# The first input quarter in two transfers, the latent gate's transposes four at a time in wider turns, and memory attention with two heads per visit

## The chip, the cores and the metric

The program runs on one core of one Trainium2 chip. The metric is the device time of one execution in microseconds (us), lower is better. All inputs lie in device memory at the start and the output lies there at the end.

## What is computed

The reference chains two transformer blocks on an input of 256 rows and 2048 columns in float32. The part around the change, cut down:

```python
def second_block(x, ...):
    h = rms_norm(x, norm_g)
    proj = h @ w_in                    # also mem_q, mem_z, g_mem, mla_z, g_mla ...
    mla_y = mla_attention(c_q, c_kv, ...)              # 16 heads of 128
    o_mla = (mla_y * silu(mla_z)) @ w_mla_out
    mem_y = memory_attention(mem_q, mem, ...)          # 4 heads of 256, 256 memory rows
    o_mem = (mem_y * silu(mem_z)) @ w_mem_out
    merged = sigmoid(g_conv) * o_conv + sigmoid(g_mla) * o_mla + sigmoid(g_mem) * o_mem
    return x + merged @ w_o

def memory_attention(q_raw, mem, ...):
    q = rms_norm(q_raw.reshape(b, s, 4, 256), qn_g)
    sc = einsum("bqhd,bmhd->bhqm", q, k) * 256 ** -0.5
    p = softmax(sc, axis=-1)
    return einsum("bhqm,bmhd->bqhd", p, v)
```

The first block (sliding window attention, gated linear attention, a feed-forward part with 5632 hidden columns) comes before it and reads the input x through a norm.

## The kernel before

**Granules.** All weights stream once through the core. A piece of two k-tiles by 512 columns (512 KB, a "granule") is loaded by SyncE's queue into one of 8 buffers `raw`. ScalarE copies it to a rounded format (`w_hi`, L1112), VectorE computes what the rounding left (`w_lo`, L1520), and TensorE does 12 matmuls of 512 columns with it (L483 to L485: hi by hi, hi by lo, lo by hi) into an accumulator. There are 4 pairs of `w_hi` and `w_lo` (`SPL`), so ScalarE may split granule n only when TensorE has finished granule n-4 (`w_used`), and TensorE starts a granule when its `w_lo` is done (`lo_done`). A chunk is the 8 (or 4) granules of one product of 512 columns.

**Units.** Everything else on TensorE is a "unit": a group of transposes or small matmuls into one of four PSUM banks. `unit_src` says that its input lies ready, `unit_done` that it is filled, `unit_free` that its bank was read. Two ring counters walk on all engines alike. Afterwards the activations that were turned are split as the weights are: ScalarE writes `x_hi` (`split_unit`, L1124), VectorE `x_lo` (`low_part`, L1614), where VectorE first asks ScalarE for each (`ask_high`, L1603).

**Background.** Where TensorE would wait between the units of an attention part, the code puts granules of following chunks. `background(...)` names the chunks, and `back(k)` does k granules on TensorE. On ScalarE and VectorE `W.back(k)` splits as many granules as bring them 4 ahead of the place where TensorE stands before these k, and after it the lead is what is left:

```python
n = min(SPL - self.lead, self.most)
...
self.ahead(n)
while self.finished:
    self.take(self.finished.pop(0))
self.most -= n
self.lead += n - k
```

A chunk that is finished is taken (`take`) in the next `W.back` or in `W.back_end`; for a gate chunk that is a tanh by ScalarE in two instructions (L1158). `W.back_end` takes what is finished and then splits on until 4 granules of the next chunk are done. Each engine runs its own stream in the order written; nothing is reordered at run time.

**Memory attention** (`for h2 in range(2)`) does two heads in each of two passes. In a pass TensorE does the chunks `ez` and `eq`, and then two `ge` chunks (16 granules, here g0 to g15) in the background of the heads. Before, each head has five visits: turn the query (`turn_pair`), scores (L843), turn the probabilities, values (L860), turn the result, with `back` of 3 at the start and of 2, 2, 1, 1 and 1 or 0 after the visits. The first pass is followed by the `ez` chunk of the second, and the second by `mem_out`; their granules are z0, z1, ... here.

**The latent gate** turns the 2048 columns of the gated latent attention in eight units of four transposes among the granules of the `gm` chunks.

**The start**: SyncE issues the first quarter of x (512 columns, `x_quarter(0)`, 512 KB) ahead of granule 0. TensorE turns the norm's gains (16 rows from ScalarE's queue), turns the quarter in two units, does 16 transposes of the identity, and then granule 0, which needs the first unit split and `w_lo` of granule 0.

## Time and profile before

| | before |
|---|---|
| time, median of 3 runs | 2531.14 us (2531.11 to 2531.54) |
| time of the profiled execution | 2530.99 us |
| its span, first to last instruction | 2529.2 us |
| TensorE busy | 2517.1 us, 11622 matmuls |
| VectorE busy | 1545.0 us |
| ScalarE busy | 1134.5 us |
| mean granted TensorE clock | 0.999 |
| HBM traffic | 459.90 MB read, 183 GB/s over the span |

The profiled execution took 1.8 us more than its span, and its time lies 0.15 us below the median. A matmul's bar in the trace is longer than the step to the next one, as matmuls are pipelined: what a matmul costs is read from the start of one to the start of the next.

### The profile page before, as it was taken

The numbers are of one execution on the slowest core, as the hardware profiler recorded it, in microseconds if no ns is written. First come the engines' busy times: TensorE is split into PE (matmuls) and PEld (weight loads), VectorE is DVE, ScalarE is ACT, GpSimd is POOL, SyncE is SP. The second block draws the span as 40 slices with busy tenths as digits, with TensorE's granted clock in tenths as the row PEclk, the third lists the DMA queues.
The fourth block names the chain that finished last, engine by engine and source line by source line (L and its number), as shares of the span: only waits on it lengthen the run. The fifth ranks groups of instructions, "written<-read, shape, count | busy, mean of one in ns | idle before, by whom it ended". The sixth has DMA issues, their size and how long they took to land. (4 is left out here: it accounts for less than half of the span.)

```text
span 2529.2 us, 30214 instructions
## 1 busy us (share of the span) xinstructions
PE 2517.1 (100%) x11622; PEld 2078.1 (82%) x11622; DVE 1545.0 (61%) x2115; ACT 1134.5 (45%) x1441; POOL 0.2 (0%) x4
## 2 busy tenths in 40 slices
PE   9999999999999999999999999999999999999999
PEld 7777778888888888888888888888888888888887
DVE  6666664466556555557556765567557757664554
ACT  5444434444444444443545454434435555544443
POOL 0000000000000000000000000000000000000000
PEclk9999999999999999999999999999999999999999
DMA  9655456566666666655556555565665455556554
GB/s 272 209 167 159 134 165 193 191 213 190 190 183 186 187 191 192 188 187 188 194 195 205 184 183 175 166 185 186 190 188 175 155 171 176 157 182 182 186 190 135
DMA packets 234795, 464.34 MB, mean 184 GB/s; under 512 B 19290, under 2 KB 26112, under 8 KB 234272
## 3 DMA queue, kind: packets, MB, share of 16 engines
q1 hardware_dynamic: 233440, 458.37, 58.2%
q10 hardware_dynamic: 1216, 4.07, 0.5%
q8 instruction: 92, 1.51, 0.2%
q14 instruction: 47, 0.39, 0.0%
HBM read 459.90 MB, written 2.49 MB: 183 GB/s over the span
## 5 line engine op out<-in xcount | busy, mean ns | idle before, releaser
L1520 DVE TENSOR_TENSOR w_lo<-raw,w_hi 128x1024 fp32r<-128x1024 f32 x864 | 1040.8, 1219 | 799.7 <-ACT w_hi L1112 783.2
L1112 ACT ACTIVATE w_hi<-raw 128x1024 fp32r<-128x1024 f32 x864 | 905.1, 1056 | 1132.9 <-PE acc L485 1025.8
L483 PE MATMUL acc<-w_hi,x_hi_A 128*128 128x512 f32 x1880 | 744.6, 396 | 1.6 <-DVE w_lo L1520 1.6
L485 PE MATMUL acc<-w_hi,x_lo_A 128*128 128x512 f32 x1880 | 733.5, 390 | 0.0
L484 PE MATMUL acc<-w_lo,x_hi_A 128*128 128x512 f32 x1880 | 732.7, 390 | 0.0
L483 PE MATMUL acc<-w_hi,x_hi_B 128*128 128x512 f32 (+1 forms) x1216 | 473.2, 389 | 0.0
L485 PE MATMUL acc<-w_hi,x_lo_B 128*128 128x512 f32 (+1 forms) x1216 | 470.2, 387 | 0.0
L484 PE MATMUL acc<-w_lo,x_hi_B 128*128 128x512 f32 (+1 forms) x1216 | 469.8, 386 | 0.0
L483 PEld LDWEIGHTS acc<-w_hi,x_hi_A 128*128 128x128 f32 x1880 | 353.3, 188 | 84.5 <-issue 11.3
L485 PEld LDWEIGHTS acc<-w_hi,x_lo_A 128*128 128x128 f32 x1880 | 353.2, 188 | 74.8
L484 PEld LDWEIGHTS acc<-w_lo,x_hi_A 128*128 128x128 f32 x1880 | 353.6, 188 | 71.0 <-issue 0.5
L483 PEld LDWEIGHTS acc<-w_hi,x_hi_B 128*128 128x128 f32 x1216 | 228.4, 188 | 45.2 <-issue 1.4
L485 PEld LDWEIGHTS acc<-w_hi,x_lo_B 128*128 128x128 f32 x1216 | 228.2, 188 | 45.1
L484 PEld LDWEIGHTS acc<-w_lo,x_hi_B 128*128 128x128 f32 x1216 | 228.4, 188 | 44.0
L784 PE MATMUL acc<-w_hi,x_hi_B 128*128 128x512 f32 x176 | 68.7, 390 | 0.0
L786 PE MATMUL acc<-w_hi,x_lo_B 128*128 128x512 f32 x176 | 68.5, 389 | 0.0
L785 PE MATMUL acc<-w_lo,x_hi_B 128*128 128x512 f32 x176 | 68.5, 389 | 0.0
L784 PE MATMUL banks<-w_hi,x_hi_B 128*128 128x512 f32 x176 | 68.5, 389 | 0.0
L785 PE MATMUL banks<-w_lo,x_hi_B 128*128 128x512 f32 x176 | 68.5, 389 | 0.0
L786 PE MATMUL banks<-w_hi,x_lo_B 128*128 128x512 f32 x176 | 68.5, 389 | 0.0
L2183 DVE TENSOR_TENSOR x_lo_B<-arena,x_hi_B 128x256 fp32r<-128x256 f32 x88 | 31.5, 420 | 12.9 <-ACT x_hi_B L1342 12.8
L786 PEld LDWEIGHTS acc<-w_hi,x_lo_B 128*128 128x128 f32 x176 | 33.0, 188 | 6.9
(268 smaller groups left out, 1277.9 us busy)
## 6 DMA issues: line engine op xcount, KB each, us to landing
raw<-in_w_in_dram SPq DMA_DIRECT2D x376, 512.0 KB, 3.9
raw<-in_w_ffn_gate_dram SPq DMA_DIRECT2D x88, 512.0 KB, 3.9
raw<-in_w_ffn_up_dram SPq DMA_DIRECT2D x88, 512.0 KB, 4.3
raw<-in_w_ffn_down_dram SPq DMA_DIRECT2D x88, 512.0 KB, 4.4
raw<-in_w_out_dram SPq DMA_DIRECT2D x32, 512.0 KB, 4.5
raw<-in_w_mem_kv_dram SPq DMA_DIRECT2D x32, 512.0 KB, 4.4
raw<-in_w_mla_out_dram SPq DMA_DIRECT2D x32, 512.0 KB, 4.4
raw<-in_w_o_dram SPq DMA_DIRECT2D x32, 512.0 KB, 4.6
```

Source lines behind the costliest of these rows:

```text
L483: mm(o, xh, hi[:, k, :], start=(kt == first_k), stop=False)
L484: mm(o, xh, lo[:, k, :], start=False, stop=False)
L485: last = mm(o, xl, hi[:, k, :], start=False, stop=(kt == (last_k or c.kts) - 1))
L784: mm(o[q][t], xh, hi, start=first, stop=False)
L785: mm(o[q][t], xh, lo, start=False, stop=False)
L786: ins = mm(o[q][t], xl, hi, start=False, stop=last)
L1112: ins = act.activation(w_hi[:, s, 0:n], raw[:, r, 0:n], ACT.Copy)
L1520: ins = dve.tensor_tensor(w_lo[:, s, 0:n], raw[:, r, 0:n], w_hi32[:, s, 0:n], ALU.subtract)
L2183: ins = TT(XL["B"][:, b + k, :], ffT[:, o + k, :], XH["B"][:, b + k, :].bitcast(F32), ALU.subtract)
```

## The change

The first quarter of x is loaded as two eighths of 256 columns, one before and one after granule 0, each with a semaphore of its own (`x_first`), and each of the two units of the first turn waits for its own eighth. In the latent gate two units (eight transposes) are done in each of four turns, with two `back` calls between the turns (`GM_BACK` is now pairs). In memory attention the two heads of a pass are done together: five visits of two units each, with 4, 3, 3, 3 and 3 granules ahead of them (`MEM_BACK`); `eqT`, `mem_scores` and `mem_probs` have two buffers, and VectorE's small steps for two heads are one instruction.

```diff
...
-GM_FIRST, GM_BACK = 3, (3, 3, 3, 3, 3, 2, 2, 2)
+GM_FIRST, GM_BACK = 3, ((3, 3), (3, 3), (3, 2), (2, 2))
...
-        mem_scores, mem_probs = area(38, 2), area(40, 2)
+        mem_scores, mem_probs = (area(38, 2), area(2, 2)), (area(40, 2), area(42, 2))
...
+        MEM_BACK = 4, 3, 3, 3, 3
...
-        eqT = area(36, 2).rearrange("p (k s) -> p k s", k=2)
+        eqT = tuple(area(kb_, 2).rearrange("p (k s) -> p k s", k=2) for kb_ in (36, 0))
...
-            x_quarter(0)
+            def x_eighth(k):
+                o = slice(k * CW // 2, (k + 1) * CW // 2)
+                sp.dma_start(xres[:, :, o], ap["x"].rearrange("(t p) n -> p t n", p=P)[:, :, o]).then_inc(x_first[k], 16)
+
+            x_eighth(0)
             G = Count()
             for name, n, chunks in SEG:
                 def granule(dst_size, src, shape):
@@ -430,6 +436,8 @@
                     dst = raw[:, s, 0:dst_size].rearrange("p (k n) -> p k n", k=shape)
                     sp.dma_start(dst, src).then_inc(landed[s], 16)
                     G.n += 1
+                    if G.i is None and G.n == 1:
+                        x_eighth(1)
                     if G.i is None and G.n in (2, 4, 6):
                         x_quarter(G.n // 2)
...
-            turn_x(0)
+            for p in range(2):
+                pe.wait_ge(x_first[p], 16)
+                unit(turn_from(cols(xres, 0), p * 256))
...
-                back(3)
-                for hh in range(2):
-                    h = 2 * h2 + hh
+                back(MEM_BACK[0])
+                heads = (2 * h2, 2 * h2 + 1)
+                for _ in heads:
                     unit(turn_pair)
-                    back(2)
-
-                    def fill(bk, s, h=h):
+                back(MEM_BACK[1])
+                pe.wait_ge(unit_free, U.at())
+                for hh, h in enumerate(heads):
+                    def fill(bk, s, h=h, hh=hh):
                         for t in range(T):
                             for k in range(2):
-                                last = mm(bk[:, t * 256:(t + 1) * 256], eqT[:, k, t * P:(t + 1) * P], memkT[:, (h + 2) % EH, k, :],
+                                last = mm(bk[:, t * 256:(t + 1) * 256], eqT[hh][:, k, t * P:(t + 1) * P], memkT[:, (h + 2) % EH, k, :],
                                           start=(k == 0), stop=(k == 1))
                         return last
-                    pe.wait_ge(unit_free, U.at())
                     unit(fill)
-                    back(2)
-
-                    def fill(bk, s):
-                        for k in range(4):
-                            last = tr(bk[:, k * P:(k + 1) * P], mem_scores[:, k * P:(k + 1) * P])
-                        return last
-                    unit(fill)
-                    back(1)
-
-                    def fill(bk, s, h=h):
+                back(MEM_BACK[2])
+                for hh in range(2):
+                    unit(lambda bk, s, hh=hh: turn_four(bk, mem_scores[hh]))
+                back(MEM_BACK[3])
+                for hh, h in enumerate(heads):
+                    def fill(bk, s, h=h, hh=hh):
                         for t in range(T):
                             for k in range(2):
-                                last = mm(bk[:, t * 256:(t + 1) * 256], mem_probs[:, (2 * t + k) * P:(2 * t + k + 1) * P],
+                                last = mm(bk[:, t * 256:(t + 1) * 256], mem_probs[hh][:, (2 * t + k) * P:(2 * t + k + 1) * P],
                                           memv[:, k, h * ED:(h + 1) * ED], start=(k == 0), stop=(k == 1))
                         return last
                     unit(fill)
-                    back(1)
+                back(MEM_BACK[4])
+                for _ in heads:
                     unit(turn_pair)
-                    back(1 - hh)
...
-            for p in range(KT // 2):
-                unit(turn_from(cols(silz, p // 2), (p % 2) * 256))
-                back(GM_BACK[p])
+            for j in range(KT // 4):
+                turn_quarter(cols(silz, j))
+                for k in GM_BACK[j]:
+                    back(k)
...
+            for k in range(2):
+                act.wait_ge(x_first[k], 16)
...
-                W.back(3)
+                W.back(MEM_BACK[0])
+                W.back(MEM_BACK[1])
                 for hh in range(2):
-                    W.back(2)
                     act.wait_ge(unit_done, W.U.at(1))
                     for k in range(2):
                         g = GCOL["mem_qn_g_2"] + k
-                        ins = act.activation(eqT[:, k, :], W.bank()[:, k * S:(k + 1) * S], ACT.Copy, scale=gcol[:, g:g + 1])
+                        ins = act.activation(eqT[hh][:, k, :], W.bank()[:, k * S:(k + 1) * S], ACT.Copy, scale=gcol[:, g:g + 1])
                     ins.then_inc(unit_free, 1)
                     skip_units(1)
-                    W.back(2)
+                W.back(MEM_BACK[2])
+                for hh in range(2):
                     act.wait_ge(act_req, W.R.at(1))
                     for t in range(T):
-                        o = slice(t * 256, (t + 1) * 256)
-                        ins = act.activation(mem_scores[:, o], W.bank()[:, o], ACT.Exp, scale=float(ED) ** -0.5,
-                                             bias=sm[:, 16 + t:17 + t], accum_out=sm[:, 24 + t:25 + t])
+                        o, k = slice(t * 256, (t + 1) * 256), 2 * hh + t
+                        ins = act.activation(mem_scores[hh][:, o], W.bank()[:, o], ACT.Exp, scale=float(ED) ** -0.5,
+                                             bias=sm[:, 16 + k:17 + k], accum_out=sm[:, 24 + k:25 + k])
                     ins.then_inc(act_done, 1)
                     W.R.next()
-                    W.back(1)
-                    W.back(1)
-                    W.back(1 - hh)
-                    skip_units(3)
+                    skip_units(1)
+                W.back(MEM_BACK[3])
+                W.back(MEM_BACK[4])
+                skip_units(4)
+                for hh in range(2):
                     split_unit("B", 8 + 4 * h2 + 2 * hh)
                 W.back_end()
...
             W.back(GM_FIRST)
-            for p in range(KT // 2):
-                W.back(GM_BACK[p])
-                split_unit("B", 2 * p)
+            for j in range(KT // 4):
+                for k in GM_BACK[j]:
+                    W.back(k)
+                for p in range(2):
+                    split_unit("B", 4 * j + 2 * p)
...
-                    ins = TT(stage[:, W.U.slot(4, 5 * hh), :].rearrange("p (t n) -> p t n", t=T), a[:, :, hh * ED:(hh + 1) * ED],
+                    ins = TT(stage[:, W.U.slot(4, hh), :].rearrange("p (t n) -> p t n", t=T), a[:, :, hh * ED:(hh + 1) * ED],
...
+                dve.sem_inc(unit_src, 1)
+                SRC.n += 1
                 W.background(2)
-                W.back(3)
+                W.back(MEM_BACK[0])
+                W.back(MEM_BACK[1])
+                dve.sem_inc(unit_src, 2)
+                SRC.n += 2
+                W.U.next(2)
+                W.back(MEM_BACK[2])
                 for hh in range(2):
-                    if hh:
-                        dve.sem_inc(unit_src, 1)
-                        SRC.n += 1
-                    W.back(2)
-                    dve.sem_inc(unit_src, 1)
-                    SRC.n += 1
-                    W.U.next()
-                    W.back(2)
-                    dve.wait_ge(unit_done, W.U.at(1))
-                    dve.tensor_reduce(sm[:, 16:18], W.bank().rearrange("p (t k) -> p t k", t=T), AX.X, ALU.max, negate=True).then_inc(step, 1)
+                    dve.wait_ge(unit_done, W.U.at(1 + hh))
+                    most = sm[:, 16 + 2 * hh:18 + 2 * hh]
+                    dve.tensor_reduce(most, W.bank(hh).rearrange("p (t k) -> p t k", t=T), AX.X, ALU.max, negate=True).then_inc(step, 1)
                     dve.wait_ge(step, V.next())
-                    TS(sm[:, 16:18], sm[:, 16:18], float(ED) ** -0.5, None, ALU.mult).then_inc(act_req, 1)
+                    TS(most, most, float(ED) ** -0.5, None, ALU.mult).then_inc(act_req, 1)
                     dve.wait_ge(act_req, REQ.next())
+                for hh in range(2):
                     dve.wait_ge(act_done, W.R.next())
                     dve.sem_inc(unit_free, 1)
                     W.U.next()
                     dve.sem_inc(unit_src, 1)
                     SRC.n += 1
-                    dve.reciprocal(sm[:, 24:26], sm[:, 24:26]).then_inc(step, 1)
-                    dve.wait_ge(step, V.next())
-                    TT(sm[:, 24:26], sm[:, 24:26], r_two, ALU.mult).then_inc(step, 1)
-                    dve.wait_ge(step, V.next())
+                dve.reciprocal(sm[:, 24:28], sm[:, 24:28]).then_inc(step, 1)
+                dve.wait_ge(step, V.next())
+                both = sm[:, 24:28].rearrange("p (h t) -> p h t", h=2)
+                TT(both, both, r_two.unsqueeze(1).to_broadcast([P, 2, T]), ALU.mult).then_inc(step, 1)
+                dve.wait_ge(step, V.next())
+                for hh in range(2):
                     dve.wait_ge(unit_done, W.U.at(1))
-                    CP(mem_probs, W.bank()).then_inc(unit_free, 1)
+                    CP(mem_probs[hh], W.bank()).then_inc(unit_free, 1)
                     dve.wait_ge(unit_free, W.U.next())
                     dve.sem_inc(unit_src, 1)
                     SRC.n += 1
-                    W.back(1)
+                W.back(MEM_BACK[3])
+                for hh in range(2):
                     dve.wait_ge(unit_done, W.U.at(1))
-                    b = W.bank()
-                    ns = stage[:, W.U.slot(4, 1), :].rearrange("p (t n) -> p t n", t=T)
+                    ns = stage[:, W.U.slot(4, 2), :].rearrange("p (t n) -> p t n", t=T)
                     for t in range(T):
-                        ins = STT(ns[:, t, :], b[:, t * 256:(t + 1) * 256], sm[:, 24 + t:25 + t], ezs[:, t, hh * ED:(hh + 1) * ED],
+                        k = 24 + 2 * hh + t
+                        ins = STT(ns[:, t, :], W.bank()[:, t * 256:(t + 1) * 256], sm[:, k:k + 1], ezs[:, t, hh * ED:(hh + 1) * ED],
                                   ALU.mult, ALU.mult)
                     ins.then_inc(unit_free, 1)
                     dve.wait_ge(unit_free, W.U.next())
                     dve.sem_inc(unit_src, 1)
                     SRC.n += 1
-                    W.back(1)
-                    W.back(1 - hh)
+                W.back(MEM_BACK[4])
+                for hh in range(2):
                     low_part("B", 8 + 4 * h2 + 2 * hh)
                 W.back_end()
...
```

What stands on ScalarE at the end of the first pass of memory attention, behind the exponentials of the scores. `landedN` is the semaphore of raw buffer N, which tells the granules apart: landed7 is g14 in both, landed0 g15, landed1 z0, landed2 z1, landed3 z2, landed4 z3. Before:

```order
L1392 ACTIVATE arena,sm<-banks,sm 128x256
L1112 ACTIVATE w_hi<-raw 128x1024 [waits w_used,landed1]
L1112 ACTIVATE w_hi<-raw 128x1024 [waits w_used,landed2]
L1112 ACTIVATE w_hi<-raw 128x1024 [waits w_used,landed3]
L1112 ACTIVATE w_hi<-raw 128x1024 [waits w_used,landed4]
L1158 ACTIVATE arena<-acc1,sm 128x512 [waits w_used]
L1158 ACTIVATE arena<-acc1,sm 128x512
L1124 ACTIVATE x_hi_B<-banks 128x512 [waits act_req,unit_done]
L1112 ACTIVATE w_hi<-raw 128x1024 [waits w_used,landed5]
```

The same place in the changed kernel, where the tanh is L1165, the split of a weight L1119 and that of an activation L1131:

```order
L1119 ACTIVATE w_hi<-raw 128x1024 [waits w_used,landed6]
L1165 ACTIVATE arena<-acc0,sm 128x512 [waits w_used]
L1165 ACTIVATE arena<-acc0,sm 128x512
L1119 ACTIVATE w_hi<-raw 128x1024 [waits w_used,landed7]
L1119 ACTIVATE w_hi<-raw 128x1024 [waits w_used,landed0]
L1119 ACTIVATE w_hi<-raw 128x1024 [waits w_used,landed1]
L1131 ACTIVATE x_hi_B<-banks 128x512 [waits act_req,unit_done] x2
L1165 ACTIVATE arena<-acc1,sm 128x512 [waits w_used]
L1165 ACTIVATE arena<-acc1,sm 128x512
L1119 ACTIVATE w_hi<-raw 128x1024 [waits w_used,landed2]
L1119 ACTIVATE w_hi<-raw 128x1024 [waits w_used,landed3]
```

Before, z0 to z3 are split ahead of the last activation split; now z0 alone is, and z1 stands behind two activation splits and the tanh of the last `ge` chunk.

VectorE at its place between the scores and the end of the first pass, in the changed kernel (L2350 copies turned probabilities, L2360 scales the values of a head, L1533 is `w_lo`, L1627 is `x_lo`):

```order
L2350 COPY arena<-banks 128x512 [waits unit_done,step]
L2350 COPY arena<-banks 128x512 [waits unit_free,unit_done]
L1533 TENSOR_TENSOR w_lo<-raw,w_hi 128x1024 [waits unit_free,hi_done]
L1533 TENSOR_TENSOR w_lo<-raw,w_hi 128x1024 [waits hi_done] x2
L2360 SCALAR_TENSOR_TENSOR stage<-banks,sm,arena 128x256 [waits unit_done]
L2360 SCALAR_TENSOR_TENSOR stage<-banks,sm,arena 128x256
L2360 SCALAR_TENSOR_TENSOR stage<-banks,sm,arena 128x256 [waits unit_free,unit_done]
L1627 TENSOR_TENSOR x_lo_B<-banks,x_hi_B 128x512 [waits act_done,unit_done]
L1627 TENSOR_TENSOR x_lo_B<-banks,x_hi_B 128x512 [waits unit_free,act_done,unit_done]
```

Both copies, and later both heads' scalings, now stand ahead of the next `w_lo`; before, one of each did (L2334 and L2343).

## Rows read from the trace of the kernel before

**Rows 1.** The page's busy times: us, share of the span, count.

```profile
PE 2517.1 (100%) x11622; PEld 2078.1 (82%) x11622; DVE 1545.0 (61%) x2115; ACT 1134.5 (45%) x1441; POOL 0.2 (0%) x4
```

**Rows 2.** Waits of TensorE: total us, times, longest.

```profile
PE acc L483 <- DVE w_lo L1520: 1.6, 4, 0.6
```

**Rows 3.** Timeline of TensorE around one gate unit: start, us, instruction.

```profile
2262.12 0.39 PE L485 MATMUL acc<-w_hi,x_lo_A 128*128 128x512 f32 x1
...
2264.84 0.39 PE L485 MATMUL acc<-w_hi,x_lo_A 128*128 128x512 f32 x1
2265.07 0.60 PE L566 MATMUL banks<-cst,arena 128*128 128x128 f32 x4
...
2268.05 0.39 PE L485 MATMUL acc<-w_hi,x_lo_A 128*128 128x512 f32 x1
```

**Rows 4.** The same around a turn of eight transposes.

```profile
2374.79 0.39 PE L485 MATMUL acc<-w_hi,x_lo_B 128*128 128x512 f32 x1
...
2378.40 0.39 PE L485 MATMUL acc<-w_hi,x_lo_B 128*128 128x512 f32 x1
```

**Rows 5.** TensorE at the end of the first memory pass.

```profile
1546.83 0.60 PE L566 MATMUL banks<-cst,stage 128*128 128x128 f32 x4
...
1550.02 0.39 PE L483 MATMUL acc<-w_hi,x_hi_A 128*128 128x512 f32 x1
```

**Rows 6.** ScalarE there; in brackets its idle time and what ended it.

```profile
1548.05 1.25 ACT L1158 ACTIVATE arena<-acc,sm 128x512 f32<-128x512 f32 x2
1549.19 0.60 ACT L1124 ACTIVATE x_hi_B<-banks 128x512 fp32r<-128x512 f32 x1
1550.28 1.06 ACT L1112 ACTIVATE w_hi<-raw 128x1024 fp32r<-128x1024 f32 x1 [0.49 <-PE acc L485]
```

**Rows 7.** VectorE in the first memory pass.

```profile
1515.76 0.69 DVE L2334 COPY arena<-banks 128x512 f32<-128x512 f32 x1 [2.88 <-PE banks L566]
1516.60 2.36 DVE L1520 TENSOR_TENSOR w_lo<-raw,w_hi 128x1024 fp32r<-128x1024 f32 x2
...
1520.17 0.88 DVE L2343 SCALAR_TENSOR_TENSOR stage<-banks,sm,arena 128x256 f32<-128x256 f32 x2 [1.21 <-PE banks L860]
...
1549.90 0.69 DVE L1614 TENSOR_TENSOR x_lo_B<-banks,x_hi_B 128x512 fp32r<-128x512 f32 x1 [0.49 <-ACT x_hi_B L1124]
```

**Rows 8.** TensorE: the units that these VectorE rows read.

```profile
1515.05 0.60 PE L566 MATMUL banks<-cst,arena 128*128 128x128 f32 x4
...
1518.24 1.89 PE L860 MATMUL banks<-arena 128*128 128x256 f32 x8
```

**Rows 9.** ScalarE: two activation splits in a row, each asked for by VectorE.

```profile
1725.49 0.84 ACT L1127 ACTIVATE x_hi_B<-banks,gcol 128x256 fp32r<-128x256 f32 x2 [5.34 <-DVEq L1603]
1727.47 0.84 ACT L1127 ACTIVATE x_hi_B<-banks,gcol 128x256 fp32r<-128x256 f32 x2 [1.14 <-DVEq L1603]
```

**Rows 10.** TensorE in the gated linear attention.

```profile
279.17 1.95 PE L700 MATMUL banks<-cst,arena 128*128 128x2 f32 x16 [0.25 <-DVEq L1978]
...
282.36 0.63 PE L485 MATMUL acc<-w_hi,x_lo_A 128*128 128x512 f32 x1
282.79 0.63 PE L483 MATMUL acc<-w_hi,x_hi_A 128*128 128x512 f32 x1
```

**Rows 11.** Windows: stretch, busy us of PE, PEld, DVE, ACT, POOL; granted clock, DMA share, GB/s.

```profile
6.00:10.00 4.00, 4.00 (x25) 3.92 (x24) 2.08 (x4) 3.21 (x6) 0.00 (x0) 1.00 1.04 401
58.00:66.00 8.00, 8.00 (x39) 6.70 (x38) 6.78 (x11) 2.91 (x3) 0.00 (x0) 1.00 1.14 140
...
282.00:285.40 3.40, 3.40 (x10) 2.64 (x9) 2.24 (x2) 0.00 (x0) 0.00 (x0) 0.50 0.55 157
```

**Rows 12.** Timeline of the first microseconds, all three engines.

```profile
5.79 1.97 PE L566 MATMUL banks<-cst,xres 128*128 128x128 f32 x8
6.79 1.06 ACT L1112 ACTIVATE w_hi<-raw 128x1024 fp32r<-128x1024 f32 x1 [3.61 <-DMA raw<-in_w_in_dram]
7.55 2.61 PE L566 MATMUL acc<-cst 128*128 128x128 f32 x16
9.02 0.87 DVE L1619 SCALAR_TENSOR_TENSOR x_lo_A<-banks,gcol,x_hi_A 128x256 fp32r<-128x256 f32 x2
10.00 0.50 PE L483 MATMUL acc<-w_hi,x_hi_A 128*128 128x512 f32 x1
```

9 lines of the change are left out of this document (6 added, 3 removed).

## The prediction

> **What bounds the kernel now.** First the page's busy times: TensorE is busy for 2517.1 of 2529.2 us, the other two engines for 61% and 45% [rows 1]. The next question is whether TensorE waits anywhere: after the start, its longest list entry is 1.6 us in four waits for `w_lo` [rows 2]. So TensorE's own stream is the time. It can shrink only where a unit costs less or at the start, and it grows by every wait for a granule. The last view to read is therefore the order on ScalarE and VectorE, which feed it, with the durations of the timeline. A granule is 12 steps of 0.227 us: 2264.84 - 2262.12 = 2.72 us for 12 [rows 3].
>
> **What wider turns save.** From the last matmul ahead of a turn of four transposes to the twelfth behind it there are 12 steps and 3.21 us: the turn costs 3.21 - 2.72 = 0.49 us [rows 3]. A turn of eight costs 3.61 - 2.72 = 0.89 us [rows 4]. Two fours cost 0.98, so each joining saves 0.09 us. The gate joins four pairs: 0.36 us. Memory attention joins five pairs of units in each of two passes; two of the five are small matmuls, for which no joined pair stands in the trace. The bounds are nothing and the 0.49 - 4 x 0.10 = 0.09 us of the transposes; I take the latter, since the cost is that of leaving and entering the stream of granules: 10 x 0.09 = 0.9 us. Together 1.3 us, with 0.8 as the other end. The number of transposes, matmuls and splits is the same. VectorE's joined small steps save it some tenths of a us, worth nothing while it isn't waited for.
>
> **The gate on the other engines.** The two activation splits now stand behind two `W.back`. With a lead of 1 to 2 granules before the second, it brings 4 ahead, and TensorE then has at least two granules (5.4 us) while ScalarE spends two times 0.60 us and VectorE two times 0.69 [rows 6, 7]. The first `back` of each pair stands ahead of the splits as before. Nothing waits; cost 0.
>
> **Memory attention: the lead.** By the rule `lead += n - k`, the old list (3, then 2, 2, 1, 1, 1, 2, 2, 1, 1, 0) ends with a lead of 4: z0 to z3 of the next chunk are split before the last activation split, as ScalarE's order shows. The new list (4, 3, 3, 3, 3) ends with 4 - 3 = 1: z0 alone. Behind it ScalarE now has two activation splits, the second of which must be asked for by VectorE after its first `x_lo`, then the tanh of the last `ge` chunk, and only then `w_hi` of z1. TensorE needs z1 one granule after the last turn. Let S be the start of that turn's transposes.
>
> When TensorE needs z1: before, with four transposes, the thirteenth matmul behind them starts at 1550.02 - 1546.83 = 3.19 us [rows 5]. With eight it is 0.89 - 0.49 = 0.40 later: S + 3.6.
>
> When z1 is ready: an engine that waits for the first unit of a turn starts at 1515.76 - 1515.05 = 0.71 after S [rows 7, 8]. ScalarE's first split runs from 0.71. Where two splits follow each other by request, the second starts 1.98 us after the first, of which 0.84 is the split and 0.87 an `x_lo` in two parts [rows 9, 12]; 0.27 is left for the handovers. Here split and `x_lo` are 0.60 and 0.69 [rows 6, 7], so the second starts at 0.71 + 0.60 + 0.69 + 0.27 = 2.27. The tanh starts some 0.09 before its end, at 2.78, and the next instruction starts 1549.19 - 1548.05 = 1.14 behind it, at 3.92 [rows 6]. `w_hi` takes 1.06, to 4.98 [rows 6], `w_lo` starts at once and takes 1.2 (2.36 for two) [rows 7]: 6.2, and some hundredths later TensorE can go on, at S + 6.3. TensorE stands still for 6.3 - 3.6 = 2.7 us, in each of the two passes (behind the second it is the second granule of `mem_out`): 5.4 us. Its cover before was the lead of 4, 8.2 us of granules. z2 follows 1.2 us behind z1 and TensorE needs 2.7 for z1, so nothing stacks up behind it.
>
> **Two thinner places.** After the turn of the probabilities VectorE copies both heads before the next `w_lo`: first copy at S + 0.71, 0.69 long, then 0.15 until the next (1516.60 - 1516.45), again 0.69 and 0.15, then 1.2 [rows 7]: S + 3.6, just when TensorE needs it (lead 1, eight transposes). After the values the second head's scaling starts one unit (1.75 us) behind the first: 1520.17 - 1518.24 + 1.75 + 0.88 + 0.15 + 1.2 = 5.9 us [rows 7, 8], where TensorE needs it after two units of 1.75 less a step and a granule, at about 6.1. Bounds 0 and 0.3 us each time; I take 0.1 in all.
>
> **What a stop does to the clock.** This case has one place where TensorE does next to nothing: 16 matmuls of 2 columns over 1.95 us with a short wait ahead of them. Right behind it matmuls start 0.43 us apart instead of 0.227, and the stretch from 282.0 to 285.4 has a granted clock of 0.50, the lower of the two levels (1.2 GHz) [rows 10, 11]. That costs 8 x 0.2 = 1.6 us. A stop of 2.7 us is a longer lapse than that one, so I expect the same behind most of them, at 1.2 to 1.6 us (less when the low stretch begins while TensorE still stands): 1.4 each, 2.8 for two.
>
> The Trainium skill (TensorE: Matmul & The Clock Gate, "HAM oscillation") sets the bar higher: the stream that it shows losing its clock stands in waits of some 3 to 5 us. By that bar neither stop would cost more than itself. The trace disagrees, since a lapse of about 2 us did it.
>
> **The start.** Now the first matmul starts at 10.00, when the 16 transposes of the identity end and VectorE's first `x_lo` (9.02 + 0.87) is done; the two are within 0.1 us [rows 12]. The eighth lets granule 0 land some 0.6 us earlier (half of 512 KB at 401 GB/s [rows 11]), which moves `w_hi` (6.79), `w_lo` and `x_lo`. TensorE's stream doesn't move with it: turn, second turn, 16 transposes are in order, and the second turn now waits for an eighth that lands behind granule 0, about when that landed before, at 6.8, or a few tenths later as its runs are half as long. The eight transposes of now run from 5.79 at 0.21 us each [rows 12], so the first four end at 6.6 and TensorE waits 0.2 to 0.5 us. While the clock is low the lost time is small in transposes at the fast level: I take +0.1 us. The other bound: the nearest rows with 1 KB runs, the copies of the bias table, move 140 GB/s with the DMA engines full [rows 11]; an eighth then takes 1.9 us, granule 0 lands 0.6 later instead of earlier, and the second turn starts near 9.2 instead of 6.6. That would cost up to 3.5 us.
>
> The Trainium skill speaks against splitting (DMA: Bandwidth & Descriptors, "Bandwidth"): its rule is to batch to 1 MiB. Its table gives 138 GB/s at 64 KB and 341 at 1 MB, so an estimate in between for 256 KB would make the two eighths some 0.7 us longer; the sum would be +0.5 instead of +0.1. The queue here holds several loads back to back at 401 GB/s, which is why I don't take that.
>
> **Sum** against the profiled execution's 2530.99 us (span and 1.8 around it): +5.4 +2.8 -1.3 +0.1 +0.1 = +7.1, so 2538.1; against the median, 0.15 higher, 2538.2. I say 2538.2.
>
> **Rivals.** A measurement of this kernel can tell 0.2% (5.1 us) from no change.
> 1. *Forecast*: both stops, and a low clock behind at least one: +5.7 to +7.5. For it: the written order and a low stretch behind a shorter lapse. Chance 0.66.
> 2. *Stops without a low clock*, as by the skill's bar: 5.4 - 1.1 = +4.3 us, 2535.4. Against it: rows 10. Chance 0.17, of which 0.03 above the line.
> 3. *Not slower*: the lead suffices. This is one mechanism: z1 is needed at S + 3.6 and is ready before, which holds only if the second split, the tanh and `w_hi` z1 lose 2.7 us between them, for instance because the splits run ahead of the last turn. Then only the saving is left: 2531.1 - 1.1 = 2530.0. Against it: both splits wait for `unit_done` of that turn. Chance 0.08.
> 4. *The start turns bad*: 1 KB runs like those of the bias copies, or the wait between the turns keeps the clock low longer: +2 to +3.5 on top of the forecast, 2540 to 2541.7. For it: the row of 140 GB/s; against it: those copies are read back from rows that overlap. Chance 0.09.
>
> **Numbers.** 2538.2; the range must reach down to case 2 and up into case 4: 2534.9 to 2541.2, with 0.08 below and a few hundredths above. Slower 0.66 + 0.09 + 0.03 = 0.78; within 0.2% 0.14 + 0.06 = 0.20; faster 0.02, for a case that I don't see.
>
> **What would show it.** In the profile after: `PE acc <- DVE w_lo` among TensorE's waits with about 5.4 us and a longest of 2.7, both one granule behind the last turn of a pass, with ScalarE's two splits and tanh in front of that `w_hi`; a granted clock of 0.5 in a stretch behind one or both; eight-transpose turns in the gate at 0.89 us; the first matmul still at 10.0 to 10.2. The forecast is wrong if the stops are absent or under 2 us, if the clock holds, or if the start moves by more than half a us.

## The result and the profile after

The changed kernel takes 2538.11 us (median of 10 runs, 2536.09 to 2539.45), the kernel before in the same session 2531.59 us (10 runs, 2531.11 to 2531.86). The ratio is 1.0026, with a 95% interval of 1.0018 to 1.0035: slower by some 6.5 us. The profiled execution of the changed kernel took 2538.93 us, with a span of 2537.1 us, 7.9 us more than the span of 2529.2 before.

The page's busy times of the changed kernel (compare [rows 1]):

```profile
PE 2519.1 (99%) x11622; PEld 2079.1 (82%) x11622; DVE 1544.2 (61%) x2111; ACT 1133.5 (45%) x1441; POOL 0.2 (0%) x4
```

The work is the same, with the same count of matmuls. TensorE is busy for 2.0 us more while the span is 7.9 us longer, so most of the difference is waiting. The waits of TensorE in the changed kernel (total us, times, longest), which answer to [rows 2]:

```profile
PE acc L491 <- DVE w_lo L1533: 6.6, 6, 2.5
PE banks L574 <- DMA arena<-in_norm_mix_g_dram: 4.6, 1, 4.6
PE banks L574 <- DMA xres<-in_x_dram: 1.6, 1, 1.6
```

Before, 1.6 us in four waits stood for `w_lo`. Now there are six waits and 6.6 us: two new ones of 2.5 us. And there is a new wait of 1.6 us for x. TensorE around the first new wait, at the end of the first memory pass (compare [rows 5]):

```profile
1547.44 1.03 PE L574 MATMUL banks<-cst,stage 128*128 128x128 f32 x8
1548.23 0.48 PE L491 MATMUL acc<-w_hi,x_hi_A 128*128 128x512 f32 x1
...
1550.82 0.39 PE L493 MATMUL acc<-w_hi,x_lo_A 128*128 128x512 f32 x1
1553.71 0.50 PE L491 MATMUL acc<-w_hi,x_hi_A 128*128 128x512 f32 x1 [2.50 <-DVE w_lo L1533]
1554.05 0.40 PE L492 MATMUL acc<-w_lo,x_hi_A 128*128 128x512 f32 x1
```

One granule behind the turn the next matmul comes 2.89 us later instead of 0.23: 2.66 us lost. The page's 2.50 is the idle time that is left when the bar of the last matmul is taken off, as bars overlap the steps. The first step behind the stop is 0.34, another 0.11. ScalarE there (compare [rows 6]):

```profile
1548.07 0.60 ACT L1131 ACTIVATE x_hi_B<-banks 128x512 fp32r<-128x512 f32 x1 [10.95 <-PE banks L574]
1549.62 0.60 ACT L1131 ACTIVATE x_hi_B<-banks 128x512 fp32r<-128x512 f32 x1 [0.95 <-DVEq L1616]
1550.12 1.26 ACT L1165 ACTIVATE arena<-acc,sm 128x512 f32<-128x512 f32 x2
1551.26 3.90 ACT L1119 ACTIVATE w_hi<-raw 128x1024 fp32r<-128x1024 f32 x4
```

And VectorE (compare [rows 7]):

```profile
1548.78 0.69 DVE L1627 TENSOR_TENSOR x_lo_B<-banks,x_hi_B 128x512 fp32r<-128x512 f32 x1 [4.80 <-ACT x_hi_B L1131]
1550.33 0.69 DVE L1627 TENSOR_TENSOR x_lo_B<-banks,x_hi_B 128x512 fp32r<-128x512 f32 x1 [0.86 <-ACT x_hi_B L1131]
1552.43 4.63 DVE L1533 TENSOR_TENSOR w_lo<-raw,w_hi 128x1024 fp32r<-128x1024 f32 x4 [1.41 <-ACT w_hi L1119]
```

This is a chain in which each engine waits for the other: turn, split, `x_lo`, split, tanh, `w_hi` of z1, `w_lo` of z1. ScalarE idles for 10.95 us ahead of it, because z0 was the last granule that it might split before the activations; the time to do z1 was there, and the order didn't use it. The second pass ends alike, and there the clock falls as well:

```profile
1653.43 0.50 PE L491 MATMUL acc<-w_hi,x_hi_B 128*128 128x512 f32 x1 [2.47 <-DVE w_lo L1533]
...
1654.23 0.48 PE L491 MATMUL acc<-w_hi,x_hi_B 128*128 128x512 f32 x1
1654.51 0.63 PE L492 MATMUL acc<-w_lo,x_hi_B 128*128 128x512 f32 x1
1654.94 0.63 PE L493 MATMUL acc<-w_hi,x_lo_B 128*128 128x512 f32 x1
...
1657.50 0.53 PE L493 MATMUL acc<-w_hi,x_lo_B 128*128 128x512 f32 x1
1657.87 0.40 PE L491 MATMUL acc<-w_hi,x_hi_B 128*128 128x512 f32 x1
```

From 1654.23 to 1657.87 nine steps take 3.64 us, where 9 x 0.227 = 2.04 would do: 1.60 us lost. Three windows of the changed kernel, the gated linear attention and the first microseconds behind each stop (the number ahead of the DMA share is the granted clock; compare [rows 11]):

```profile
282.00:286.00 4.00, 4.00 (x24) 3.28 (x23) 3.38 (x4) 0.40 (x2) 0.00 (x0) 1.00 0.54 166
1552.00:1556.00 4.00, 2.29 (x10) 1.89 (x11) 3.57 (x4) 3.16 (x4) 0.00 (x0) 1.00 0.29 55
1654.00:1658.00 4.00, 4.00 (x12) 3.13 (x11) 2.77 (x3) 0.88 (x1) 0.00 (x0) 0.57 0.80 244
```

There is one low stretch, behind the second stop. Behind the first the clock stays at 2.4 GHz. And in the gated linear attention, where the kernel before ran at 0.50 [rows 11], it now stays up: the low stretch that the forecast took as its model isn't in this profile. At the start TensorE does this (compare [rows 12]):

```profile
4.76 1.11 PE L574 MATMUL banks<-cst,xres 128*128 128x128 f32 x4
7.52 1.11 PE L574 MATMUL banks<-cst,xres 128*128 128x128 f32 x4 [1.65 <-DMA xres<-in_x_dram]
8.43 3.62 PE L574 MATMUL acc<-cst 128*128 128x128 f32 x16
11.70 0.78 PE L491 MATMUL acc<-w_hi,x_hi_A 128*128 128x512 f32 x1
```

The second eighth landed at 7.5, so the transposes of the identity begin 0.88 us later than before, and they take 3.27 us until the first matmul instead of 2.45, as all of them run at the low level: the trace's record of the clock has it rise at 12.57 us, before at 8.97. (The windows' column of the granted clock leaves out what lies ahead of this rise, which is why it can show 1.00 there.) The first matmul starts 1.70 us late. Nor did granule 0 gain: ScalarE's first `w_hi` starts at 6.80, before at 6.79. How much of this is the kernel's and how much this one execution's, experiment 11 tells.

**Where the 7.9 us are.** Two places cut the span: the short matmuls of the gated linear attention [rows 10], which start at 281.31 instead of 279.17, and the turn that follows them in the same part, at 286.50 instead of 285.35. So the start lost 2.1 us, the low stretch that isn't there gave back 1.0, and from that turn to the end it is 2250.6 us instead of 2243.9, +6.7. In that are two stops, of 2.66 and 2.63, two steps of restart of 0.11 and 0.10 and one low stretch of 1.6, together 7.1; what is left, -0.4, is what the wider turns save, with everything small.

### The profile page after: what moved, and what is told of

The parts are those of the page before. It is cut to its first block and busy times, and to the rows that moved or that the text cites. A ratio compares the mean times of both kernels' runs of the same rounds, so it can differ in the third digit from the quotient of the medians.

```text
span 2537.1 us, 30206 instructions
## 1 busy us (share of the span) xinstructions
PE 2519.1 (99%) x11622; PEld 2079.1 (82%) x11622; DVE 1544.2 (61%) x2111; ACT 1133.5 (45%) x1441; POOL 0.2 (0%) x4
## 3 DMA queue, kind: packets, MB, share of 16 engines
q8 instruction: 92, 1.51, 0.2%
## 5 line engine op out<-in xcount | busy, mean ns | idle before, releaser
L1533 DVE TENSOR_TENSOR w_lo<-raw,w_hi 128x1024 fp32r<-128x1024 f32 x864 | 1039.9, 1219 | 788.2 <-ACT w_hi L1119 771.5
L1119 ACT ACTIVATE w_hi<-raw 128x1024 fp32r<-128x1024 f32 x864 | 904.4, 1055 | 1118.7 <-PE acc L493 1011.0
L493 PEld LDWEIGHTS acc<-w_hi,x_lo_B 128*128 128x128 f32 x1216 | 228.6, 188 | 45.5
L794 PEld LDWEIGHTS banks<-w_hi,x_hi_B 128*128 128x128 f32 x176 | 33.0, 188 | 6.9
```

The costliest lines, as they stand in the source:

```text
L493: last = mm(o, xl, hi[:, k, :], start=False, stop=(kt == (last_k or c.kts) - 1))
L794: mm(o[q][t], xh, hi, start=first, stop=False)
L1119: ins = act.activation(w_hi[:, s, 0:n], raw[:, r, 0:n], ACT.Copy)
L1533: ins = dve.tensor_tensor(w_lo[:, s, 0:n], raw[:, r, 0:n], w_hi32[:, s, 0:n], ALU.subtract)
```

## Experiments

The kernels that were compared with each other ran on the same chip. "Before" in the measurements is the median of the kernel before in the same session. Three edits apply the three parts of the change alone: the lists and the visits of memory attention (its diff is the memory part of the diff above), the loads of the first quarter, and the turns of the gate.

**1. Memory attention alone.**

> Before plus the two-head visits of memory attention alone. If the two stops for w_lo of the second granule (z1) behind each pass are the loss: two waits of about 2.5 us at VectorE's w_lo, +5.3 us for them, -0.8 us for the joined units, and up to 1.6 us for each low-clock stretch that follows a stop; the low stretch of the gated linear attention (279 to 285 us) stays as before. So +4.5 to +7.7 us, middle +6. If instead the loss of the changed kernel sits mostly at the start, this kernel is within 2 us of before.

Measured: 2538.21 us (9 runs, 2536.50 to 2538.76), before 2531.42; ratio 1.0025, 95% 1.0015 to 1.0035. Its waits of TensorE and two windows, the one behind the first stop and the one behind the second:

```profile
PE acc L484 <- DVE w_lo L1519: 6.6, 6, 2.5
```

```profile
1552.00:1556.00 4.00, 4.00 (x11) 3.13 (x12) 3.27 (x3) 1.36 (x2) 0.00 (x0) 0.57 0.72 219
1654.00:1658.00 4.00, 4.00 (x19) 3.29 (x19) 3.15 (x4) 1.76 (x2) 0.00 (x0) 1.00 0.75 231
```

The same six waits, the same 2.5 us, and all of the slowdown: the memory part is the cause. There is again one low stretch, but this time behind the first stop. The low stretch of the gated linear attention, which was expected to stay, isn't there.

**2. The whole change, with the lead restored.** An empty `W.back(0)` on ScalarE and VectorE brings them 4 ahead before the last activation splits; TensorE looks for the split activations one granule earlier, which this needs.

```diff
                 W.back(MEM_BACK[4])
+                W.back(0)
...
-                        if g == c.grans - 1:
+                        if g == c.grans - 2:
                             pe.wait_ge(x_split, XS.n)
```

> The changed kernel with one W.back(0) more on ScalarE and VectorE behind the last back of a pass, so that z1 to z3 are split ahead of the last activation splits as before; TensorE's matmuls and their order are those of the changed kernel (its wait for the split activations in mem_out stands one granule earlier, which that order needs). If the lead is the cause: no wait at z1, 5.3 us and the low clock behind the stops are gone, and it lies within 1.5 us of before. If the joined copies and scalings on VectorE or the joined small matmuls are the cause, the waits stay or move and it stays 4 us or more above before.

Measured: 2530.79 us (11 runs, 2530.31 to 2531.51), ratio to before 0.9998 (0.9989 to 1.0007), against 1.0026 for the change. Its waits of TensorE:

```profile
PE acc L491 <- DVE w_lo L1534: 1.6, 4, 0.6
```

Both stops are gone, the list is that of [rows 2] again, and with them all 6.5 us. All other parts of the change are still in this kernel. ScalarE's order shows where the tanh went:

```profile
1546.80 1.06 ACT L1119 ACTIVATE w_hi<-raw 128x1024 fp32r<-128x1024 f32 x1 [1.66 <-PE acc L493]
1547.76 1.25 ACT L1165 ACTIVATE arena<-acc,sm 128x512 f32<-128x512 f32 x2
1548.91 0.59 ACT L1131 ACTIVATE x_hi_B<-banks 128x512 fp32r<-128x512 f32 x1
```

The same split, the same tanh, the same two activation splits, only with granules ahead of them: the lead is what was missing, not the work. The clock was at 1.00 throughout, and no low stretch stood anywhere.

**3. and 4. The start alone and the gate alone.**

> Before plus the first quarter in two transfers alone. If the start costs what the changed kernel's profile shows, the second turn waits for its eighth until about 7.5 us, the first matmul comes at about 11.7 instead of 10.0 and this kernel is about 2 us slower up to the first granules; in all +2 us, or +1 us if the low-clock stretch at 282 us goes as it did in the changed kernel's profile. If the transfer is hidden by the identity transposes, as the prediction had it, +0.1 us.

> Before plus the wider turns of the latent gate alone. Four joinings at 0.05 to 0.09 us: -0.2 to -0.36 us, and no wait of TensorE in the gate. The rival, that both splits behind two backs are late, would show waits of TensorE for w_lo or for a bank there, and a time above before.

Measured: start alone 2531.31 us (11 runs), ratio 0.9999 (0.9990 to 1.0008); gate alone 2531.34 us (11 runs), ratio 0.9999 (0.9990 to 1.0008). TensorE at the start of the first of them:

```profile
5.57 1.11 PE L573 MATMUL banks<-cst,xres 128*128 128x128 f32 x4
7.60 1.11 PE L573 MATMUL banks<-cst,xres 128*128 128x128 f32 x4 [0.91 <-DMA xres<-in_x_dram]
8.51 3.07 PE L573 MATMUL acc<-cst 128*128 128x128 f32 x16
11.33 0.48 PE L490 MATMUL acc<-w_hi,x_hi_A 128*128 128x512 f32 x1
```

The second turn starts at 7.6 here too. The first matmul is 1.33 us late, the short matmuls of the gated linear attention stand at 280.56 (+1.39), but its turn stands only 0.40 later than before (285.75), since the low stretch of before isn't there. The span is 0.5 us longer. Neither expectation of the slower case, +2 or +1 us, came out in the medians, which differ by 0.1 us. The gate alone has its low stretch at 282.5 as before and a span of 2529.3, so nothing was saved that could be measured. From the first gate turn to the end (2265.36 to 2529.3, before 2265.07 to 2529.2) it takes 263.94 us instead of 264.13: 0.2 us where 0.36 was forecast.

**5. Gate and memory attention with the lead restored**, the start as before.

> The version that the runs so far point to: the gate's wider turns and memory attention two heads per visit with the lead of before restored, the start as before. If the lead was the only loss and joining saves 0.05 to 0.09 us each, -0.8 to -1.2 us against before, no wait of TensorE above 0.6 us behind the start. If the joined scalings hide another wait, it lies at or above before.

Measured: 2531.00 us (11 runs), ratio 0.9998 (0.9989 to 1.0007), waits for `w_lo` 1.6 us in four. From the turn in the gated linear attention (285.62) to the end of the span (2529.1) it takes 2243.5 us, 0.4 less than before. That is what all the joinings bring once the stops are gone. Experiments 2 and 9, which have all joinings and no stops as well, take 2243.4 and 2243.3 us for the same part.

**6. The lead restored by the list**, with memory attention alone changed.

```diff
-        MEM_BACK = 4, 3, 3, 3, 3
+        MEM_BACK = 4, 4, 3, 3, 2
```

> The two-head visits alone with granules 4, 4, 3, 3, 2 ahead of the visits in place of 4, 3, 3, 3, 3: the lead behind a pass is 2 instead of 1, all else as in the run with the visits alone. By the chain S + 6.3 us, TensorE needs the third granule at S + 3.6 + 2.7 = 6.3, so a stop of 0 to 0.3 us in place of 2.5, no low clock behind it, and a time within 1 us of before. If the stop is not a matter of the lead but of the last activation splits as such, it stays at 2.5 us.

Measured: 2531.04 us (11 runs, 2530.62 to 2532.07), ratio 0.9999 (0.9990 to 1.0008). Its waits of TensorE:

```profile
PE acc L484 <- DVE w_lo L1519: 1.6, 4, 0.6
```

With 2 granules behind the last visit instead of 3, `lead += n - k` ends at 4 - 2 = 2, z1 is split ahead of the activations, and TensorE has two granules to do meanwhile. One granule moved in a table of five numbers takes away both stops. It is the second, independent way to the same end as experiment 2.

**7. Both eighths ahead of granule 0**, with the start alone changed.

```diff
             x_eighth(0)
+            x_eighth(1)
...
-                    if G.i is None and G.n == 1:
-                        x_eighth(1)
```

> Before plus the quarter in two transfers, both ahead of granule 0. If the second turn's wait (until 7.5 us) comes from its place behind granule 0, it is gone or under 0.3 us here, granule 0 lands at 6.8 us or some tenths later, and the first matmul comes at 10.0 to 10.5. If 1 KB runs are slow in themselves, granule 0 lands beyond 7.3 us and the first matmul beyond 10.8.

**8. The identity's transposes between the two turns**, with the start alone changed.

```diff
-            for p in range(2):
-                pe.wait_ge(x_first[p], 16)
-                unit(turn_from(cols(xres, 0), p * 256))
+            pe.wait_ge(x_first[0], 16)
+            unit(turn_from(cols(xres, 0), 0))
             c = next_one("qa")
             for _ in range(16):
                 tr(acc[1][:, 0, 0:P], ident)
+            pe.wait_ge(x_first[1], 16)
+            unit(turn_from(cols(xres, 0), 256))
```

> Before plus the quarter in two transfers as in the changed kernel, with the 16 transposes of the identity between the two turns, so that TensorE has work while the second eighth lands. If the late start of that kernel comes from TensorE standing still there (fewer transposes done, the clock rising later), the clock rises by 9 to 10 us and the first matmul comes at 10.0 to 10.3. If the rise of the clock is set by something else, it comes as late as in the run with the transfers alone (10.9 us).

Measured: experiment 7, 2530.74 us (11 runs), ratio 0.9998 (0.9989 to 1.0007), span 2528.6; experiment 8, 2530.63 us (11 runs), ratio 0.9997 (0.9988 to 1.0006), span 2527.8. TensorE at the start of 7:

```profile
4.51 1.97 PE L572 MATMUL banks<-cst,xres 128*128 128x128 f32 x8
6.28 2.44 PE L572 MATMUL acc<-cst 128*128 128x128 f32 x16
10.19 0.50 PE L489 MATMUL acc<-w_hi,x_hi_A 128*128 128x512 f32 x1 [1.48 <-DVEq L1536]
```

And of 8:

```profile
4.84 1.11 PE L573 MATMUL banks<-cst,xres 128*128 128x128 f32 x4
5.75 3.49 PE L573 MATMUL acc<-cst 128*128 128x128 f32 x16
9.08 0.60 PE L573 MATMUL banks<-cst,xres 128*128 128x128 f32 x4
9.43 0.48 PE L490 MATMUL acc<-w_hi,x_hi_A 128*128 128x512 f32 x1
```

With both eighths first there is no wait between the turns. TensorE is done early, but then waits for VectorE, and the first matmul stands at 10.19, where it stood before (10.00): granule 0 is behind 512 KB of x, as in the kernel before. With the transposes of the identity in the gap, the wait for the second eighth is covered, the clock rises at 8.98 and the first matmul stands at 9.43 (9.94 in experiment 9, with the rise at 10.19). With the same loads and the old order it stands between 10.96 and 11.70 in four profiles (experiment 11). So the start's late matmul goes with the wait between the turns and the work queued behind it, not with the loads as such. In time neither differs from before beyond the interval.

**9. All three parts, the lead restored, and the identity between the turns.**

> All three parts of the change with both repairs: the lead restored behind each memory pass, and the identity transposes between the two turns of the first quarter. If the parts add: first matmul at 9.4 to 9.6 us (-0.5), joinings -0.8 to -1.2, so 1.3 to 1.7 us below before (2529.8), up to 1 us less where the low stretch of the gated linear attention is absent. If the parts cancel through the clock, it lies within 0.5 us of before.

Measured: 2529.84 us (11 runs, 2529.45 to 2530.51), before 2531.46 (21 runs); ratio 0.9994 (0.9985 to 1.0003), span 2527.7. It is the lowest median of all, 1.6 us below the kernel before, and its highest run lies 0.95 us below the median of before; the interval still holds 1, so a gain isn't shown.

**10. One granule split between the activations and the tanh**, with memory attention alone changed: z1 is split ahead of the tanh instead of behind it.

```diff
                     split_unit("B", 8 + 4 * h2 + 2 * hh)
+                W.ahead(1)
                 W.back_end()
...
                     low_part("B", 8 + 4 * h2 + 2 * hh)
+                W.ahead(1)
                 W.back_end()
```

> The two-head visits alone, with one granule (z1) split behind the activation splits but ahead of the tanh of the last ge chunk. The chain of the prediction gives the tanh 1.14 us of the stop; if that is right, each stop shrinks from 2.5 to 1.4 us (the profile's figure), 2.3 us in all. If no low clock follows a stop of this size, it lies at +2 to +2.5 us against before; if one follows each, at +4 to +5.5. If the tanh is not in the chain, the stops stay at 2.5 us.

Measured: 2534.40 us (11 runs, 2533.61 to 2535.52), before 2531.46; ratio 1.0012 (1.0003 to 1.0021), span 2532.1. The end of the first pass on TensorE:

```profile
1546.06 1.03 PE L567 MATMUL banks<-cst,stage 128*128 128x128 f32 x8
...
1549.44 0.39 PE L486 MATMUL acc<-w_hi,x_lo_A 128*128 128x512 f32 x1
1551.18 0.50 PE L484 MATMUL acc<-w_hi,x_hi_A 128*128 128x512 f32 x1 [1.35 <-DVE w_lo L1520]
```

The matmul stands 5.12 us behind the start of the turn, in the changed kernel 6.27: the tanh was 1.15 us of the chain, by the row of the one (1.14 from its start to the next instruction [rows 6]) and by the difference of the two. The stop is 1.74 - 0.23 = 1.51 us instead of 2.66, and behind neither stop does the clock fall in this profile. The second stop is 1.48. Both stops and two restarts of 0.11 are 3.2 us, and the kernel is 2.9 us slower than before by the medians and by the spans. What holds for the profiled execution need not hold for all eleven runs: five of them have a mean granted clock of 0.999, so a low stretch stood somewhere in these, in which place isn't on record.

**11. and 12. A second profile of the changed kernel and of the kernel before.**

> The changed kernel itself, one more look. Its runs spread over 3.4 us where those of before spread over 1.2. If low-clock stretches behind the stops come and go from run to run, the two stops are again 2.5 us each, and the number of low stretches and the time differ from the first look by 1 to 1.6 us for each; if the stops themselves vary, their lengths differ.

> The kernel before, unchanged, for one more look at its start and at the unit of 16 matmuls of 2 columns. In the profiles so far the low stretch of the granted clock behind that unit (8 slow steps, about 1.0 to 1.6 us) stood where the clock had risen at 8.97 and 9.42 us at the start, and was absent where it had risen at 9.75 to 12.57, and in two kernels with an altered start (7.34 and 8.98). If it belongs to the start of this kernel, this look shows a rise near 9 us and a granted clock of about 0.5 in the window from 282 to 285.4, and a span of 2529.2 within 0.3 us. If rise and low stretch vary from one execution to the next whatever the kernel, the rise or the stretch may differ here: a rise behind 9.7 us should then come with no low stretch, and the span should still be within 0.5 us of 2529.2.

Measured: the changed kernel 2537.69 us with a span of 2535.9, the kernel before 2530.40 us with a span of 2528.6. The windows of the changed kernel behind its first and its second stop:

```profile
1553.00:1557.00 4.00, 4.00 (x13) 3.11 (x12) 2.89 (x3) 1.07 (x3) 0.00 (x0) 0.62 0.78 246
1654.00:1658.00 4.00, 4.00 (x18) 3.31 (x19) 3.18 (x3) 2.34 (x3) 0.00 (x0) 1.00 0.65 191
```

The window of the kernel before in the gated linear attention, where [rows 11] had a stretch at 0.50, and the turn behind it:

```profile
282.00:286.00 4.00, 3.61 (x20) 2.70 (x19) 3.05 (x4) 1.06 (x1) 0.00 (x0) 1.00 0.49 137
```

```profile
284.68 0.71 PE L707 MATMUL banks<-arena 128*128 128x128 f32 x4 [0.39 <-DVEq L1994]
```

The same program has its low stretch behind the second stop in one execution and behind the first in another; and the kernel before has one in the gated linear attention in one execution and none in the next. So neither belongs to a program.

The start of the changed kernel isn't the same in its second profile either. ScalarE's first `w_hi`, and TensorE's second turn and first matmul:

```profile
6.04 1.06 ACT L1119 ACTIVATE w_hi<-raw 128x1024 fp32r<-128x1024 f32 x1 [2.88 <-DMA raw<-in_w_in_dram]
```

```profile
6.78 1.11 PE L574 MATMUL banks<-cst,xres 128*128 128x128 f32 x4 [0.75 <-DMA xres<-in_x_dram]
10.96 0.57 PE L491 MATMUL acc<-w_hi,x_hi_A 128*128 128x512 f32 x1
```

Granule 0 is there 0.76 us earlier than in the first profile, and the second eighth 0.74 earlier, both about as the prediction had them. Still the first matmul stands at 10.96, as the clock rises only at 11.16. The start has to be read over all profiles that have it:

| start | profiles | second turn | first `w_hi` | clock rises | first matmul | 16 matmuls of 2 columns |
|---|---|---|---|---|---|---|
| of the changed kernel | changed, 2, 3, 11 | 6.78 to 7.60 | 5.74 to 6.80 | 10.87 to 12.57 | 10.96 to 11.70, mean 11.27 | 280.16 to 281.31, mean 280.61 |
| of the kernel before | before, 1, 4, 5, 6, 10, 12 | with the first | 6.66 to 6.98 | 8.97 to 11.45 | 10.00 to 10.91, mean 10.42 | 279.17 to 280.44, mean 279.66 |

The changed start is later by about 0.9 us on average. The 2.1 us above come from setting the latest start of the one kind against the earliest of the other.

The second profile of the changed kernel against that of the kernel before, neither with a low stretch in the gated linear attention, is the cleaner pair: 2535.9 - 2528.6 = 7.3 us. The turn of the gated linear attention stands at 285.35 against 284.68, +0.7 for the start, and from there to the end it is 2250.55 against 2243.92, +6.6.

In the second profile of the kernel before the first matmul starts at 10.42 instead of 10.00, and the span is yet 0.6 us shorter: +0.3 at the short matmuls (279.49), -1.0 for the stretch.

## Why the prediction was right, and where it was not

**The time**, 2538.2 us, and its direction came out as forecast (2538.11), and so did the mechanism that carries most of it. Not all terms did: one low stretch too many was forecast, the joinings were taken too high and the start too low, and these errors cancelled. That the sum met the median to 0.1 us is luck; the ten runs themselves spread over 3.4 us.

| term | forecast | changed against before, first profiles | second profiles (11 against 12) |
|---|---|---|---|
| stops behind the two passes | 2 x 2.7 | 2.66 + 2.63, and 0.2 for the restarts | 2.65 + 2.63, and 0.2 for the restarts |
| low clock behind stops | 2 x 1.4 | 1 x 1.6 | 1 x 1.6 |
| joined units, thinner places | -1.3 + 0.1 | -0.4 | -0.5 |
| start | +0.1 | +2.1 | +0.7 |
| low stretch of before | not considered | -1.0 | none there |
| sum (measured: of the unrounded terms) | +7.1 | +7.9 | +7.3 |

**The lead.** The working by S holds link by link: second split at S + 2.27 forecast, at 1549.62 - 1547.44 = 2.18 measured; tanh 2.78 and 2.68; `w_hi` of z1 3.92 and 3.82; `w_lo` 4.98 and 4.99; TensorE goes on at S + 6.3, measured 6.27, and needed z1 at S + 3.6, measured 1550.82 + 0.23 - 1547.44 = 3.61. Experiments 2 and 6 took the stops away in two ways, and the time with them; experiment 10 took one link out of the chain and the stop shrank by that link.

**The low clock.** The step "a stop of 2.7 us is a longer lapse than that one, so I expect the same behind most of them" was half right. A low stretch stood behind exactly one of the two stops in each of the three profiles that have them at full length (the changed kernel twice, memory attention alone once), and cost 1.6 us, not 1.4. The other runs say the same as far as they can: in the fourteen profiles the mean granted clock is 0.999 in the five with a low stretch and 1.0 in the nine without, and it is 0.999 or 0.998 in all ten runs of the changed kernel and in all nine of experiment 1, against 1.0 in all eleven of experiment 2, which has the changed kernel's start and no stops. Each run with the full stops thus had at least one low stretch, and rival 2, no low clock, is out for them. Behind the shorter stops of experiment 10 the clock held in the one profile; whether their length or their place did that is open.

**The skill's bar.** The Trainium skill (TensorE: Matmul & The Clock Gate, "HAM oscillation") shows the clock lost by a stream with waits of some 3 to 5 us; here a single stop with 2.5 us of idle time was followed by a low stretch in three of six cases, and a lapse of 1.95 us of tiny matmuls in two of fourteen. Neither always nor never fits; what the step lacked is that it differs from one execution of a program to the next.

**The start** is the step that failed: "TensorE's stream doesn't move with it" and "+0.1 us". By the prediction's own sign, a start that moves by more than half a us, this part was wrong: the first matmul stands at 11.70 and 10.96 in the two profiles of the changed kernel, not at 10.0 to 10.2. What it said of the loads held in the second profile (granule 0 at 6.04, second eighth at 6.78) and not in the first (6.80 and 7.52). What failed in both was "while the clock is low the lost time is small in transposes at the fast level": the wait between the turns leaves the work that follows it later in line, and the 16 transposes of the identity ran at the low level up to the first matmul, since the clock rose behind it, at 12.57 and 11.16. On average over the profiles it came to 0.9 us, between the +0.1 and the bound of 3.5. Of rival 4 the mechanism was thus seen, at a smaller size. How much of the late rise the wait causes isn't shown: in the seven profiles with the old start, in which the turns begin within 0.23 us of each other (5.64 to 5.87), the rise varies by 2.5 us by itself. Nor do the times on record show that loss, as start alone and before differ by 0.1 us within an interval of some 2 us to either side.

In the windows from 5 to 6 and from 6 to 7 us the changed kernel's loads move 306 and 291 GB/s in the first profile and 319 and 304 in the second, where those of before moved 357 and 393 and, in the second profile, 381 and 383. The Trainium skill's rule to batch loads (DMA: Bandwidth & Descriptors, "Bandwidth"), by which the estimate was +0.5, pointed the right way. That the size of the loads is the cause of the late matmul isn't shown: experiment 7 issues the same two halves, and its first matmul stands at 10.19.

**The low stretch of before** was read as a fixed cost of that place, in the sum's baseline. It was one execution's: the second profile of the kernel before didn't have it, and of the 85 runs of that kernel in the three sessions of the experiments 19 have a mean granted clock of 0.999, the others 1.0. These 19 are hardly slower: in the three sessions their medians are 2531.46, 2531.57 and 2531.73 us, those of the runs without 2531.42, 2531.40 and 2531.35. In the profiles the two kernels with such a stretch had an early rise of the clock at the start (8.97 and 9.42), so the earlier rise may have saved part of what the stretch costs. In a comparison of medians it is a matter of 0.04 to 0.38 us, not of 1.0.

**Joined units** were forecast at -1.3 and came to about -0.4 in all (experiment 5). In the gate the term was 0.36, measured 0.2. For memory attention (0.9) the bound of nothing lay nearer than the value taken: from the turn in the gated linear attention to the end of the span experiment 6 takes 2528.8 - 284.93 = 2243.87 us, the kernel before 2529.2 - 285.35 = 2243.85. Experiments 2, 5 and 9, which go into the activation splits with a lead of 4, take 2243.3 to 2243.5 with the gate's 0.2 in it, so there memory attention saved 0.2 to 0.4. The step to a second small matmul unit isn't cheaper by 0.09, or what it saves goes into small hesitations, such as a step of 0.34 at 1530.23 in the changed kernel, behind the turn of the probabilities; which of the two stays open.

## What to carry to other kernels

Where engines run ahead by a counted lead, work out the lead at each place where the feeding engines must wait for the fed one: joining visits left every count of work the same and still cost 6.5 us, because the list ended on a lead of 1 in front of two dependent splits and a tanh. Moving one granule in the list mended it. A low stretch of the clock that stands in one profile is a reading of one execution, and so is the length of the start: take a second profile before either goes into a baseline or a sum.

## What the runs showed of the hardware

**Whether a lapse costs TensorE its clock goes with where it falls behind the clock's rise at the start.** The trace's record of the clock gives the time of that rise, and the timeline the start of the 16 matmuls of 2 columns. In the fourteen profiles:

| kernel | clock rises | the 16 matmuls start | apart | low stretch behind them |
|---|---|---|---|---|
| 7, both eighths first | 7.34 | 279.44 | 272.10 | no |
| before | 8.97 | 279.17 | 270.20 | from 282.03 |
| 4, gate alone | 9.42 | 279.32 | 269.90 | from 282.49 |
| 1, memory attention alone | 9.75 | 279.50 | 269.75 | no |
| 8, identity between | 8.98 | 278.67 | 269.69 | no |
| 12, before again | 10.08 | 279.49 | 269.41 | no |
| 11, changed again | 11.16 | 280.16 | 269.00 | no |
| changed | 12.57 | 281.31 | 268.74 | no |

The other six (2, 3, 5, 6, 9, 10) lie between 268.99 and 269.69 and have none. The two stretches begin 273.07 us behind the rise, in both, to the hundredth. Likewise the two low stretches behind a first stop (1 and 11) begin 1552.57 - 9.75 = 1542.82 and 1553.98 - 11.16 = 1542.82 behind it, though the stops ended 0.65 and 1.45 us earlier. The full stops go the same way: of the first ones those that ended 1541.38 and 1542.17 us behind the rise were followed by a low stretch and the one at 1541.14 wasn't; of the second ones the one at 1640.86 was and those at 1642.67 and 1643.50 weren't. So a low stretch begins at a set distance from the rise and not from the lapse, and by these rows the same lapse counts or not by its distance. That distance decides is read from few cases, and no run moved a lapse alone.

**The clock's rise at the start varies, and the start with it.** In the seven profiles with the start of the kernel before, TensorE's turns begin between 5.64 and 5.87 us, and the clock rises at 8.97, 9.42, 9.75, 10.08, 10.21, 10.93 and 11.45. The first matmul follows in the same order: 10.00, 10.15, 10.31, 10.42, 10.51, 10.67 and 10.91. A rise 2.5 us later cost 0.9 us there, and 1.3 us at the 16 matmuls (279.17 against 280.44). What sets the moment of the rise these runs don't show.

**A low stretch has its price by what follows.** Behind a stop it cost 1.60 us (nine steps). In the gated linear attention it cost only 1.0: the turn stands 5.19 us behind the short matmuls without it (12) and 6.18 with it (before), since the wait of 0.39 for VectorE ahead of that turn goes.
